# A two-block model in one kernel: broadcasts of the SSD's running sums from two row groups, and the first level operands of a gated recurrence made beside its gate projections

## The edit

It has two independent parts.

- SSD: the 16 rows of running sums are copied to rows 0 to 15 as well. Even heads are broadcast from rows 0 to 15, odd ones from rows 32 to 47, and TensorE awaits both heads' operands of a pair before it issues the two broadcasts one behind the other.
- Recurrence: the first pass's levels move to ring slots that the last three projection units don't occupy (and one to `rstd`), the second set's last level and two norm buffers to the slots of these three units. VectorE makes the differences as soon as TensorE has begun the third unit from the end, and ScalarE exponentiates them ahead of the evacuation of that unit. GpSimd's zeroing of the level sums is split in two. A later weight load into a slot that holds the second set's last level waits for the last pass's level sums.

```diff
@@ -272,6 +272,42 @@
                                dest=[y[:, 2 * hh + j, :] for j in range(2)])
 
 
+        GATE_UNITS = 3
+        first_gate = [sum(UNITS[p] for _, m, p in ORDER[:ORDER.index((2, l, "hgrn")) + 1]) - GATE_UNITS for l in range(DEPTH)]
+
+        def ring_blocks(l):
+
+            gate_slots = {places[first_gate[l] + n][0] for n in range(GATE_UNITS)}
+            early, late = [], []
+            for of, blocks in ((False, early), (True, late)):
+                at = 0
+                while at + ALL <= RING * 1024:
+                    slots = range(at // 1024, (at + ALL - 1) // 1024 + 1)
+                    wrong = [n for n in slots if (n in gate_slots) != of]
+                    if wrong:
+                        at = (wrong[-1] + 1) * 1024
+                    else:
+                        blocks.append(at)
+                        at += ALL
+            return early[:6], late[:3]
+
+        def level_sets(l):
+
+            early, late = ring_blocks(l)
+            in_ring = lambda at: ring[:, at:at + ALL]
+            return [[in_ring(at) for at in early] + [rstd[:, :]],
+                    [h_sb[:, n * ALL:(n + 1) * ALL] for n in range(6)] + [in_ring(late[0])]]
+
+        def head_norm_at(l):
+
+            late = ring_blocks(l)[1]
+            return [[ring[:, at:at + ALL] for at in late[1:]]] * 2 + [level_sets(l)[1][0:2]]
+
+        def last_level_slots(l):
+
+            at = ring_blocks(l)[1][0]
+            return range(at // 1024, (at + ALL - 1) // 1024 + 1)
+
         @block.sync
         def _(sp):
             def x_pairs(v, n):
@@ -299,7 +335,7 @@
                         sp.dma_start(const[:, C_LEVEL:N_CONST], names["consts"][:, C_LEVEL:N_CONST]).then_inc(rest_in, 16)
                         sp.dma_start(x[:, :, T:ALL], names["memT"].rearrange("(k p) t -> p k t", p=P)).then_inc(rest_in, 16)
                     if phase == "out2":
-                        sp.wait_ge(levels_read, 6 * l + 5)
+                        sp.wait_ge(levels_read, 6 * l + (6 if places[unit][0] in last_level_slots(l) else 5))
                     slot, _, earlier = places[unit]
                     if earlier >= 0:
                         sp.wait_ge(w_turn, earlier + 2)
@@ -361,10 +397,6 @@
         HG_FREE = 15 * ALL
         hg_a = [tiles(HG_FREE + 2048, 3, ALL), tiles(12 * ALL, 3, ALL)]
         hg_tmp = [flat(HG_FREE, ALL), flat(HG_FREE + ALL, ALL), y_sb[:, 6144:6912], y_sb[:, 6912:7680]]
-        level_sets = [[ring[:, n * ALL:(n + 1) * ALL] for n in range(7)],
-                      [h_sb[:, n * ALL:(n + 1) * ALL] for n in range(6)] + [rstd[:, :]]]
-        head_norm_at = ([[ring[:, (7 + n) * ALL:(8 + n) * ALL] for n in range(2)]] * 2
-                        + [[level_sets[1][0], level_sets[1][1]]])
         q_exp, k_exp, k_tok = y_sb[:, 6144:6912], cpad[:, 0:ALL], y_sb[:, 6912:7680]
         level_sums = [[flat(HG_FREE, 1024), flat(HG_FREE + 1024, 1024)],
                       [h_sb[:, 6 * ALL:6 * ALL + 1024], levels_sb[:, 0:1024]]]
@@ -396,7 +428,7 @@
             (p, d), m = PASSES[i], LEVELS[n]
             early, late = level_halves(hg_a[d][:, p, :], l, d, m)
             edge = early[:, :, m - 1 if d == 0 else 0:m if d == 0 else 1].to_broadcast([P, width(l) // (2 * m), m])
-            x_early, x_late = level_halves(level_sets[i % 2][n], l, d, m)
+            x_early, x_late = level_halves(level_sets(l)[i % 2][n], l, d, m)
             eng.tensor_tensor(x_early, edge, early, ALU.subtract)
             return eng.tensor_tensor(x_late, late, edge, ALU.subtract)
 
@@ -566,11 +598,11 @@
                     pe.wait_ge(squares_ready, me.nth(squares_ready))
                     for s in parts_of(l):
                         claim(4 + s, "act")
-                        mm(banks[4 + s][:, 0:(T, CTX)[s]], cst(C_HEADS), head_norm_at[p][0][:, SPANS[s]], True,
+                        mm(banks[4 + s][:, 0:(T, CTX)[s]], cst(C_HEADS), head_norm_at(l)[p][0][:, SPANS[s]], True,
                            True).then_inc(full_for_act, 1)
 
                 for i, (p, d) in enumerate(PASSES):
-                    scaled = level_sets[i % 2]
+                    scaled = level_sets(l)[i % 2]
                     pe.wait_ge(operand_ready, me.nth(operand_ready))
                     for s in range(2):
                         claim(4 + s, "act")
@@ -954,39 +986,40 @@
                     me.link(A(e, e, ACT.Exp, scale=-1.0))
                     me.link(A(e, e, ACT.Ln, bias=1.0), act_output, wait=False)
 
+            def exponentials(l, i):
+
+                w = slice(0, width(l))
+
+                def difference():
+
+                    if i == 0:
+                        await_input()
+                    else:
+                        act.wait_ge(differences_ready, me.nth(differences_ready))
+
+                difference()
+                me.link(A(k_exp, k_exp, ACT.Exp), act_output, wait=False)
+                for n in range(7):
+                    difference()
+                    level = level_sets(l)[i % 2][n][:, w]
+                    me.link(A(level, level, ACT.Exp), act_output, wait=False)
+
             def hgrn(l):
                 w = slice(0, width(l))
 
-                def exponentials(i):
-
-                    def difference():
-
-                        if i == 0:
-                            await_input()
-                        else:
-                            act.wait_ge(differences_ready, me.nth(differences_ready))
-
-                    difference()
-                    me.link(A(k_exp, k_exp, ACT.Exp), act_output, wait=False)
-                    for n in range(7):
-                        difference()
-                        level = level_sets[i % 2][n][:, w]
-                        me.link(A(level, level, ACT.Exp), act_output, wait=False)
-
                 def head_squares(p):
 
-                    me.link(A(head_norm_at[p][0][:, w], acc_o[:, w], ACT.Square), squares_ready, wait=False)
+                    me.link(A(head_norm_at(l)[p][0][:, w], acc_o[:, w], ACT.Square), squares_ready, wait=False)
 
                 def head_deviations(p):
 
-                    o = head_norm_at[p][1]
+                    o = head_norm_at(l)[p][1]
                     for s in parts_of(l):
                         bank_full()
                         me.link(A(o[:, SPANS[s]], banks[4 + s][:, 0:(T, CTX)[s]], ACT.Ln, scale=1.0 / HD, bias=EPS),
                                 freed_by_act, wait=s == parts_of(l)[-1])
                     me.link(A(o[:, w], o[:, w], ACT.Exp, scale=-0.5), root_ready, wait=False)
 
-                exponentials(0)
                 for i, (p, d) in enumerate(PASSES):
                     if i > 0:
                         await_input()
@@ -1000,7 +1033,7 @@
                     if i in (2, 4):
                         head_deviations(p - 1)
                     if i + 1 < len(PASSES):
-                        exponentials(i + 1)
+                        exponentials(l, i + 1)
                 await_input()
                 head_squares(HG_PAIRS - 1)
                 head_deviations(HG_PAIRS - 1)
@@ -1102,6 +1135,8 @@
                 attention(na_units(l), na_scores_in, na_turned_at)
                 for n in range(15):
                     b = (n % 2) * 2
+                    if n == 15 - GATE_UNITS:
+                        exponentials(l, 0)
                     if n < 6:
                         evacuate2(b, hg_z[:, n, :])
                     elif n < 9:
@@ -1114,7 +1149,6 @@
                         gate_logs(n // 3)
                     if n in (4, 7):
                         gate_keys(n // 5)
-                me.notify(act_output)
                 me.notify(inputs_read)
                 me.eng.wait_ge(freed_by_act, me.done["freed_by_act"])
                 logs()
@@ -1258,7 +1292,6 @@
                             me.link(V.tensor_tensor_scan(v, v, v, 0.0, ALU.add, ALU.bypass), wait=False)
                         dve.wait_ge(dve_step, me.done["dve_step"])
                 me.notify(gates_ready)
-                await_(act_output)
 
             def hgrn(l):
                 gates(l)
@@ -1274,7 +1307,7 @@
 
                     p, d = PASSES[i]
                     await_(act_output)
-                    x_early, x_late = level_halves(level_sets[i % 2][n], l, d, LEVELS[n])
+                    x_early, x_late = level_halves(level_sets(l)[i % 2][n], l, d, LEVELS[n])
                     k_early, _ = level_halves(hg_z[:, 3 * d + p, :], l, d, LEVELS[n])
                     _, q_late = level_halves(hg_q[:, p, :], l, d, LEVELS[n])
                     me.link(V.tensor_tensor(x_early, x_early, k_early, ALU.mult), wait=False)
@@ -1284,17 +1317,19 @@
 
                     await_(root_ready)
                     me.link(V.scalar_tensor_tensor(out=acc_o[:, w], in0=acc_o[:, w], scalar=par2(l, B_HGN),
-                                                   in1=head_norm_at[p][1][:, w], op0=ALU.mult, op1=ALU.mult))
```

(17 more changed lines are left out.)

## The computation

```python
def step(s, xs):                       # one chunk of a head, HG_CHUNK tokens
    qc, kc, gc, vc = xs
    a = jnp.cumsum(gc, axis=2)
    diff = a[:, :, :, None, :] - a[:, :, None, :, :]
    decay = jnp.exp(jnp.where(causal[:, :, None], diff, -jnp.inf))
    scores = jnp.sum(qc[:, :, :, None, :] * kc[:, :, None, :, :] * decay, axis=-1)
    o = jnp.einsum('bhts,bhsv->bhtv', scores, vc) + jnp.einsum('bhtk,bhkv->bhtv', qc * jnp.exp(a), s)
    a_last = a[:, :, -1:, :]
    s_new = jnp.exp(a_last[:, :, 0, :, None]) * s + jnp.einsum('bhsk,bhsv->bhkv', kc * jnp.exp(a_last - a), vc)
    return s_new, o
```

## Where the time went without the edit

| | |
|---|---|
| median of 3 runs | 3815.66 us (3811.54 to 3823.98) |
| profiled execution | 3824.45 us, its span 3821.3 us |
| TensorE (PE) busy | 3581.4 us, 94% |
| VectorE (DVE) busy | 1179.8 us, 31% |
| ScalarE (ACT) busy | 911.5 us, 24% |
| GpSimd (POOL) busy | 142.1 us, 4% |
| mean granted TensorE clock | 0.968 of full speed |
| chain that ended last | PE 86%, DVE 8%, ACT 2% |
| moved from HBM | 404.51 MB, 106 GB/s over the span |

### One profiled run, no edit

One profiled execution on the slowest core, in us unless ns is written; L12 is line 12 of the kernel. 1 busy time (PEld: TensorE's weight loads), 2 busy tenths in 40 slices (PEclk: granted clock), 3 DMA queues, 4 the chain that ended last, 5 costly groups with the idle time before them and its releaser, 6 DMA issues.

```text
span 3821.3 us, 46294 instructions
## 1 busy us (share of the span) xinstructions
PE 3581.4 (94%) x19542; PEld 2060.3 (54%) x19542; DVE 1179.8 (31%) x2497; ACT 911.5 (24%) x1715; POOL 142.1 (4%) x162
## 2 busy tenths in 40 slices
PE   8999999999999899999999788899999999787999
PEld 4465455654555555655657566454434656664543
DVE  1323550022323540023433685300002333762011
ACT  1343130111243220124324220211113234211110
POOL 0000000000000000000000340000000000320000
PEclk9999999999999899999999899899999999888999
DMA  4111172312111262202010001157752110012997
GB/s 146 60 51 50 60 277 88 105 45 66 56 50 56 86 245 94 94 25 106 28 34 28 1 1 56 66 206 299 272 209 95 39 42 19 1 50 105 357 341 275
DMA packets 113099, 409.60 MB, mean 107 GB/s; under 512 B 12288, under 2 KB 14464, under 8 KB 112512
## 3 DMA queue, kind: packets, MB, share of 16 engines
q1 hardware_dynamic: 112896, 406.66, 29.4%
HBM read 404.51 MB, written 2.10 MB: 106 GB/s over the span
## 4 chain that ended last, share of the span: by engine, by line
PE 86%; DVE 8%; ACT 2%; issue 1%; DMA 1%; POOL 0%; DVEq 0%; SPq 0%; ACTq 0%
PE bank L1518 84%; PE bank L1633 1%; DMA ring<-in_stream 1%; DVE work L1307 1%; DVE h_sb L2193 0%; ACT work L1880 0%; DVE ring L1281 0%; DVE work L2036 0%; DVE work L2038 0%; DVE levels L1307 0%; DVE work L1377 0%; PE bank L1705 0%; DVE cpad L1271 0%; DVE small L1376 0%; DVE ring L1280 0%
## 5 line engine op out<-in xcount | busy, mean ns | idle before, releaser
L1518 PE MATMUL bank<-h_sb,ring 128*128 128x512 f32 (+2 forms) x3200 | 1251.2, 548 | 25.1 <-ACT h_sb L920 13.4
L1518 PEld LDWEIGHTS bank<-h_sb,ring 128*128 128x128 f32 (+1 forms) x3200 | 594.2, 191 | 570.0 <-issue 529.3
L1518 PE MATMUL bank<-y_sb,ring 128*128 128x512 f32 (+1 forms) x1152 | 474.9, 574 | 9.7 <-DVEq L199 9.7
L1518 PE MATMUL bank<-work 128*128 128x128 f32 (+7 forms) x3168 | 426.2, 322 | 29.8 <-DVE small L2043 12.2
L1518 PEld LDWEIGHTS bank<-work 128*128 128x128 f32 (+2 forms) x3168 | 317.5, 180 | 123.4 <-issue 85.9
L1518 PEld LDWEIGHTS bank<-y_sb,ring 128*128 128x128 f32 x1152 | 219.8, 192 | 259.8 <-issue 245.1
L1840 ACT ACTIVATE work<-bank 128x512 f32<-128x512 f32 (+1 forms) x262 | 132.6, 520 | 798.2 <-PE bank L1518 647.2
L1518 PE MATMUL bank<-ring,h_sb 128*128 128x128 f32 (+2 forms) x2144 | 283.1, 310 | 1.4 <-ACT work L1033 0.7
L1518 PEld LDWEIGHTS bank<-ring,h_sb 128*128 128x128 f32 (+2 forms) x2144 | 231.9, 185 | 43.7 <-issue 40.9
L1518 PE MATMUL bank<-ring,work 128*64 128x512 f32 (+1 forms) x800 | 209.4, 596 | 0.5 <-DMA ring<-in_stream 0.5
L1518 PE MATMUL bank<-y_sb,work 128*64 128x128 f32 (+2 forms) x920 | 168.7, 431 | 0.0
(11 more groups left out here) (286 smaller groups left out, 3461.7 us busy)
## 6 DMA issues: line engine op xcount, KB each, us to landing
ring<-in_stream SPq DMA_DIRECT2D x578, 512.0 KB, 4.6
y_sb<-in_stream SPq DMA_DIRECT2D x110, 512.0 KB, 6.3
h_sb<-in_stream SPq DMA_DIRECT2D x40, 512.0 KB, 8.1
work<-in_stream SPq DMA_DIRECT2D x20, 512.0 KB, 9.0
work<-in_bias SPq DMA_DIRECT2D x2, 2688.0 KB, 9.1
x_sb<-in_xT SPq DMA_DIRECT2D x4, 512.0 KB, 6.7
out<-x_sb SPq DMA_DIRECT2D x8, 256.0 KB, 2.0
const<-in_consts SPq DMA_DIRECT2D x1, 1085.0 KB, 15.8
```

Of the source, the lines that this page charges most:

```text
L1518: return nc.tensor.matmul(o, a, b, start=first, stop=last, skip_group_check=True)
```

## Measured

The kernel needs nearly the same time, 0.48% less.

The kernel after takes 3803.32 us in the median of 9 runs, against 3819.13 us before; the ratio is 0.9952, with a 95% interval of 0.9939 to 0.9965. By the ratio that is about 18 us less where 32 us were forecast, and the time lies above the stated range of 3775 to 3796 us. One of the nine runs took 3888.64 us at a lower mean clock (0.932, the others 0.968 to 0.973) and is left out of the ratio. The profiled execution took 3798.74 us with a span of 3796.9 us.

The account below looks back on a forecast made before the run. The prediction took TensorE to bound both the recurrence and the SSD. It added 23 us from the recurrence and 9 us from the SSD to 32 us less, forecasting 3784 us, range 3775 to 3796.

Parts of the forecast that it names:

- The recurrence: First pass's operands made beside the last three gate units: TensorE's idle gaps mostly go, 23 us for both layers, clock included.
- the clock in layer 1: Recurrence: with TensorE kept busy, transposes and first products, 3.36 us, take about half, 2 us in each layer.
- The estimate of about 4 us: Recurrence, layer 1: state product waits for ScalarE's evacuation of transposed keys until about 4 us after the gates; 7 of 9.8 us go.
- Row groups that overlap: SSD: broadcasts from disjoint row groups run two at a time, saving 0.9 us of 1.98 us a pair.
- The count of seven pairs a layer: SSD: seven pairs of broadcasts in each of two layers give 12.6 us.
- What of it reaches the end: SSD: of 12.6 us from faster broadcasts, TensorE's waits for ScalarE's evacuations take some back, leaving 9 us.
- The case against: Row groups don't overlap, merged wait stalls TensorE 1 us a pair, recurrence's early start is given back: 3818 us; no separate chance.

## Looking back

### Why the prediction was right about the recurrence and wrong about the SSD

**The recurrence: right in mechanism and size, but for the clock in layer 1.** The prediction said that the first pass's operands, made beside the last three gate projections, remove TensorE's idle time in layer 0 nearly whole and in layer 1 down to the evacuation of the transposed keys, 23 us in all. With this part alone the kernel took 0.9938 (0.9917 to 0.9960) of the time before, 24 us less. In the full change's profile the recurrence is 13.4 us shorter in layer 0 and 7.9 us in layer 1. The estimate of about 4 us from the gates to the state product in layer 1 measured 3.7 us (3228.27 to 3231.97 us). The prediction also gave each layer 2 us for a clock that comes back once TensorE is kept busy. In layer 0 it did: the six transposes take 0.82 us instead of 1.54 us, and the level products behind them run at full clock. In layer 1 the transposes gained too (0.82 us instead of 1.54 us), but behind the wait of 2.88 us for the keys the clock was at 0.50 again, and 24 level products took 2.93 us against 1.61 us in layer 0. The sum of 23 us came out even so.

**Row groups that overlap: right.** The prediction read from the head products of the recurrence that matmuls on disjoint row groups run two at a time, and put a pair of broadcasts at 0.9 us less. The pair went from 1.98 to 1.13 us, 0.85 us. The Trainium skill says in "TensorE: Matmul & The Clock Gate", section "Part 3: Packing small matmuls — row/col tiling", that small matmuls on different row groups run concurrently in the same array; the trace agrees, with 16 rows each at rows 0 and 32. The count of seven pairs a layer was not exact: the trace has three broadcasts ahead of the stage's first modulation matmuls, then six pairs and a single one. TensorE's busy time in the two stages still fell by 12.2 us, close to the 12.6 us that the prediction had.

**What of it reaches the end: the step that failed.** The prediction counted 9 of these 12.6 us as a gain, as it took TensorE for what bounds the stage, where it is busy for 92.4 of 99.7 us. It is worth nothing. With the broadcasts' part alone the kernel took 1.0001 (0.9990 to 1.0012) of the time before. This term, 9 us forecast and 0 measured with an uncertainty of some 4 us, is the main cause of the miss. The full change measured 18 us, and the recurrence's part alone 24 us. The 5 us between them isn't separated from zero by the timings, and its cause is open.

**Why it is worth nothing.** TensorE is busy for most of the stage, but for most of the pairs it doesn't set the pace. Each head goes through VectorE's difference, ScalarE's exponential and VectorE's two products, one head behind the other, and after two heads VectorE makes the pair's output. In the timeline before, the four differences of a head take 1.13 us, the exponential 0.63 us, the two products 0.69 and 0.68 us, and the pair's output 0.75 and 0.69 us. From one pair's output to the next that makes 7.81 us (481.09 to 488.90 us), with TensorE's broadcasts in no part of it. The faster broadcasts left this step as it was, 7.81 us (506.25 to 514.06 us); four of the seven steps of each stage took this before, and three after. On average the pairs' broadcasts before follow one another 8.3 us apart (475.46 to 525.41 us for six), so the chain leaves about 0.5 us a pair. In the long steps ScalarE waits for TensorE: in the order of its queue it also evacuates the modulation rows, and the next head stands behind that. In one such step after the change ScalarE waits 3.40 us for a group of modulation matmuls, and the broadcasts are issued only behind that group, so faster broadcasts don't shorten this step either. The profile before gave the sign: TensorE waited 7.0 us in layer 0 for these evacuations, at a place where ScalarE itself stood behind VectorE.

Two more changes to the kernel bear this out. Taking some 0.4 us a head out of VectorE's difference, beside the full change, brought the shortest step from 7.81 to 7.06 us and the two stages down by 4.7 and 3.6 us; the 0.85 us a pair taken out of TensorE shortened neither (99.7 and 102.7 us before, 101.9 and 101.8 us after). With half of the modulation weights' bytes left out, so that the DMA share fell from 0.71 to 0.49, the stages stayed at 102 us: it wasn't the DMA, though its share stood at 1.0 from 478 to 490 us before.

**Why it may even cost.** What TensorE no longer does turns into gaps, and behind each gap of 2.0 us or more in the SSD stages after (2.0 to 3.7 us) its clock was low. At the first pair it waited 3.65 us for VectorE, and the two broadcasts then took 2.08 us instead of 1.13 us; after a gap of 2.13 us, 64 modulation matmuls took 3.31 us instead of 1.95 us, while ScalarE waited for them. With matmuls of no use put into the four largest gaps of each layer, the stage of one layer fell from 101.8 to 97.4 us and the kernel took 0.9932 (0.9918 to 0.9947) of before, an interval that overlaps the full change's. In the other layer a gap of 2.00 us for a weight's DMA opened in another place, and the stage stayed at 101.8 us. So that the lower clock costs time is likely, but neither shown nor sized for the whole kernel. With TensorE awaiting each head just ahead of its own broadcast again, the stages took 99.6 and 102.5 us, which doesn't settle what awaiting both heads of a pair first costs.

**The case against.** The prediction's strongest rival wanted row groups that don't overlap and a recurrence that gives its early start back. The overlap is there. Of the early start little was given back: counted from the end of the projections, layer 0's first state product came 15.1 us earlier (18.8 us before, 3.7 us after), and 13.4 us of that were left at the first output projection.

### What to carry to other kernels

A high busy share of an engine in a stage isn't a claim on the gain: add up the chain of one iteration on every other engine, and if that sum is within some per cent of the iteration's length (here 7.8 of 8.3 us), time saved on the busy engine may turn into waiting. Small waits of the busy engine for an engine that is itself waiting are the sign of it, and the cheap test is to take the same time out of the other engine. Work that can be moved beside a stage where its engines are idle can pay nearly in full, as here the first operands beside three projections: TensorE had stood idle for 23.4 us in the four gaps that they left, and the recurrence became 21.3 us shorter.

### What the runs showed of the hardware

- Two f32 matmuls of 16 rows, 128x512 each, on rows 0 to 15 and 32 to 47, took 1.13 us together and 1.98 us one behind the other, at full clock, where both came from rows 32 to 47.
- In the SSD stages after, gaps of 3.65, 2.13, 2.94 and 2.50 us on TensorE in layer 0, and of 3.53, 1.99, 2.69 and 2.50 us in layer 1, were each followed by matmuls at a lower granted clock, as here behind the first two (table by stretch):

```profile
474.26:476.30 2.04, 2.04 (x6) 0.54 (x6) 1.34 (x5) 0.63 (x1) 0.00 (x0) 0.50 1.01 412
497.04:500.28 3.24, 3.24 (x65) 2.85 (x65) 2.87 (x7) 0.00 (x0) 0.00 (x0) 0.56 1.03 405
```

- The length of one gap doesn't decide it. In the kernel before, the clock was at 0.50 from 491.5 to 498.0 us, with no gap over 0.72 us in the 5 us ahead; with the recurrence's part alone, 64 modulation matmuls behind a gap of 1.91 us ran at full clock (1.95 us).

```profile
491.50:498.00 6.50, 6.50 (x51) 4.08 (x53) 5.01 (x11) 2.23 (x4) 0.00 (x0) 0.50 0.93 371
```

- The SSD stages with the broadcasts from two row groups repeat closely between the layers and between three kernels (101.8 to 102.0 us), while the same stage without them lay at 98.2, 98.3, 99.7 and 102.7 us, at clocks of 0.95, 0.95, 0.93 and 0.91. So one profiled execution doesn't measure a change of a few microseconds in this stage, and whether the new broadcasts lower the clock isn't shown.
